# Attention: two steps' scores back to back on TensorE, and sigmoids ahead of the copies on ScalarE

## What was changed

In every even step TensorE makes the scores of the two steps n+2 and n+3, one after the other; in odd steps it makes none. ScalarE runs one step ahead with its sigmoids: those of step n+1 come before the copies of block n-7. Products, sizes and buffers stay as they were.

```diff
@@ -1364,8 +1364,10 @@
                     turn_block(n - LAG)
                 if 0 <= n - LAG - 1 < N:
                     apply(n - LAG - 1)
-                if 0 <= n + 2 < N:
-                    scores(n + 2)
+                if n % 2 == 0:
+                    for ahead in (n + 2, n + 3):
+                        if ahead < N:
+                            scores(ahead)
 
         def evacuate(eng, copy, m, h, done):
             _, _, first_q, rows = block_of(m)
@@ -1391,9 +1393,9 @@
                     nc.scalar.activation(tile[side(n) % KEEPS][:, :, lo:lo + tn], z[n % 2][:, :, 0:tn], ACT.Sigmoid,
                                          scale=scale).then_inc(done, 1)
 
-            for n in range(N + LAG):
-                if n < N:
-                    sigmoids(n)
+            for n in range(-1, N + LAG):
+                if n + 1 < N:
+                    sigmoids(n + 1)
                 if n >= LAG:
                     for h in range(2):
                         if on_act(n - LAG, h):
```

## The computation

```python
z = jnp.einsum("bqhd,bkhd->bhqk", qb, kb).astype(jnp.float32) * scale
strict = s_pos < t_pos
log_keep = jnp.where(strict, jax.nn.log_sigmoid(-z), 0.0)
after = lax.cumsum(log_keep, axis=3, reverse=True) - log_keep
weights = jnp.where(strict, jnp.exp(jax.nn.log_sigmoid(z) + after), 0.0)
outs.append(jnp.einsum("bhqk,bkhd->bqhd", weights.astype(v.dtype), vb))
```

## The kernel as it stood

| what | before |
|---|---|
| median of three runs | 2917.6 us |
| span of the profiled execution | 2911.8 us |
| TensorE busy in 1900 to 2100 us | 196.09 of 200 us, clock 1.00 |
| VectorE busy there | 173.18 us |
| ScalarE busy there | 154.12 us |
| GpSimd busy there | 123.75 us |

### Profiler output for the unedited kernel

The page is one execution under the profiler, slowest core; times in us unless marked ns, Lnnn a source line. Parts: engine busy times, 40 slices in busy tenths (PEclk is TensorE's granted clock), DMA queues, the critical chain, the costliest instruction groups (busy, mean ns, idle before and its releaser), DMA issues. The chain is left out here.

```text
span 2911.8 us, 40289 instructions
## 1 busy us (share of the span) xinstructions
PE 2760.9 (95%) x14914; PEld 2030.5 (70%) x14914; DVE 1510.3 (52%) x1689; ACT 1073.4 (37%) x1590; POOL 980.5 (34%) x700
## 2 busy tenths in 40 slices
PE   4899999999999989998998999999999999689998
PEld 3899999888888866775665555555555555478887
DVE  6111544311000001007997988988889889655554
ACT  5010111111111113111114877878778778422221
POOL 1211112112112100006875665666666666200000
PEclk6999999999999999998998999999999999899999
DMA  3222122232121121114455122121220201343231
GB/s 117 87 109 109 66 81 71 90 134 108 65 86 65 65 80 58 45 51 106 126 135 162 39 79 70 41 81 59 59 88 26 92 25 39 120 137 95 87 101 43
DMA packets 165314, 239.97 MB, mean 82 GB/s; under 512 B 11152, under 2 KB 117904, under 8 KB 157504
## 3 DMA queue, kind: packets, MB, share of 16 engines
q1 hardware_dynamic: 163456, 238.25, 25.4%
q10 hardware_dynamic: 1728, 0.03, 0.0%
HBM read 141.49 MB, written 96.76 MB: 82 GB/s over the span
## 5 line engine op out<-in xcount | busy, mean ns | idle before, releaser
L1464 POOL TENSOR_TENSOR a_w<-a_beta,a_rest 128x1024 f32<-128x1024 f32 (+2 forms) x320 | 560.7, 1752 | 352.9 <-DVE a_rest L1421 207.1
L373 PE MATMUL f_acc<-ut_hi,f_w_hi 128*128 128x512 f32 (+2 forms) x1568 | 582.2, 371 | 14.6 <-POOL f_w_lo L358 14.6
L373 PE MATMUL f_acc<-ut_lo,f_w_hi 128*128 128x512 f32 (+2 forms) x1568 | 584.4, 373 | 0.0
L373 PE MATMUL f_acc<-ut_hi,f_w_lo 128*128 128x512 f32 (+2 forms) x1568 | 582.9, 372 | 0.0
L1421 DVE TENSOR_TENSOR_SCAN a_rest<-a_keep,a_rest,a_ones 128x513 f32<-128x513 f32 x384 | 469.8, 1261 | 10.8 <-ACT a_keep L1391 10.8
L1341 PE MATMUL a_turn<-a_ident,a_w 128*128 128x128 f32 (+1 forms) x2432 | 342.7, 279 | 7.3 <-DVE a_wt L1375 6.1
L1356 PE MATMUL a_o<-a_wt,a_v 128*64 128x512 f32 (+3 forms) x1408 | 338.5, 559 | 8.9 <-DVE a_out L1431 8.9
L355 POOL TENSOR_TENSOR f_w_hi<-f_stage,f_zero 128x1024 fp32r<-128x1024 f32 x44 | 83.3, 1894 | 769.9 <-DMA f_stage<-in_w_blocks 769.9
L373 PEld LDWEIGHTS f_acc<-ut_hi,f_w_hi 128*128 128x128 f32 x1568 | 294.9, 188 | 50.8 <-issue 15.2
L1341 PEld LDWEIGHTS a_turn<-a_ident,a_w 128*128 128x128 f32 (+1 forms) x2432 | 256.5, 140 | 91.5 <-issue 65.8
L373 PEld LDWEIGHTS f_acc<-ut_lo,f_w_hi 128*128 128x128 f32 x1568 | 294.9, 188 | 34.8
(11 more groups left out here) (172 smaller groups left out, 3412.5 us busy)
## 6 DMA issues: line engine op xcount, KB each, us to landing
f_stage<-in_w_blocks SPq DMA_DIRECT2D x44, 512.0 KB, 5.5
scratch_gate<-f_row_a SPq DMA_DIRECT2D x16, 1024.0 KB, 4.6
o_g<-scratch_mixed SPq DMA_DIRECT2D x32, 512.0 KB, 5.4
scratch_xbc<-f_row_a SPq DMA_DIRECT2D x12, 1032.0 KB, 4.7
s_xc<-scratch_xbc SPq DMA_DIRECT2D x16, 768.0 KB, 5.4
scratch_k_hi<-f_row_a SPq DMA_DIRECT2D x8, 1032.0 KB, 3.9
scratch_k_lo<-f_row_b SPq DMA_DIRECT2D x8, 1032.0 KB, 6.9
n_xin<-in_x SPq DMA_DIRECT2D x16, 512.0 KB, 3.5
```

What stands on the lines that cost most here:

```text
L373: last = nc.tensor.matmul(acc[c][:, 0:tn], w[s][:, k, :], u[:, k, t0:t0 + tn], start=(k == 0 and u is ut_hi and w is w_hi), stop=(k == KB ...
L1464: nc.gpsimd.tensor_tensor(w[r % AS][:, :, 0:tn], beta[r % KEEPS][:, :, 0:tn], rest[r % RS][:, :, 1:tn + 1], ALU.mult).then_inc(w_ready, 1)
```

## On the chip

New time over old: 1.0073, so slower.

The changed kernel takes 2938.4 us against 2917.5 us: 21 us slower, a ratio of 1.0073 with an interval of 1.0058 to 1.0087. The profiled execution's span went from 2911.8 to 2937.4 us.

What follows compares the result with a forecast made beforehand. TensorE was taken as the attention's bound. Pairing the scores was to save 30 us, half was taken off for waits, and about 14 us remained: 2904 us, with a range of 2884 to 2926.

Steps and rivals of the forecast that it cites:

- TensorE as the bound: In the attention TensorE sets the pace, busy for 196.09 of 200 us, its groups following one another without a wait.
- one entry and one exit in place of two: On TensorE, entering and leaving the scores lose about 0.11 us each; pairing saves at best 0.22 us per pair of steps.
- The diagonal pairs: Diagonal steps, 20 of 44, end in a mask product, so 80 pairs save the entry alone, 0.11 us each.
- the 30 us that the forecast set as the gain before any wait: TensorE's saving in the scores over 176 pairs: about 96 x 0.22 + 80 x 0.11 = 30 us.
- Half of 30: Taken off the 30 us gain for TensorE stalls when VectorE's 0.65 us copy is caught behind a scan; about 14 us remain.
- The deadline of ScalarE: Before the next turn, ScalarE fits scores (about 1.0 us), two sigmoids (about 1.0 each) and a 0.59 us copy into 3.6 us.
- Which is why the sigmoids go first: ScalarE makes a step's sigmoids ahead of the copies, because its work before the next turn is only just in time.
- The strongest way to the other side: VectorE's copies miss the short window in most pairs by 0.3 us: 53 us lost, 2940 us; chance of slower 0.24.

## Afterwards

### Why the prediction was wrong

The forecast was 2904 us, faster; it came out at 2938.4 us, 21 us slower than the 2917.5 us before. The main cause: with the scores in pairs, every second turn has only an apply between it and the turn before, and around the diagonal, where a turn and an apply are short, the copies of the turned weights are not done by then, since ScalarE makes them behind a step's sigmoids. At 48 such places, 16 of each of three kinds of short block, the time from the apply to the next turn grew by 16 x (0.83 + 0.36 + 0.68) = 30 us, while the pairs gave back only 6.5 us in the scores. ScalarE is not alone in it: with its lateness taken away at 42 of the 48 places the kernel (with a fourth beta buffer, 2936.4 us) got back only 7 us, since VectorE's copies of the other head then came late.

- **TensorE as the bound, and one entry and one exit in place of two: right for full steps.** The second step's scores follow after 0.23 us where leaving the scores for a turn takes 0.33, and their first product takes 0.23 where it took 0.34. Some 16 us were saved where a full step comes first in its pair (88 full pairs, and 8 with a diagonal step second), where 21 were counted for 96 full pairs.
- **The diagonal pairs were to give back the entry alone, 0.11 us each, 9 us in all: wrong in sign.** A mask product stands between the two scores of such a pair. From it to scores takes 0.22 us, to a turn 0.12, and the scores' first product takes as long behind a mask as behind an apply (0.34 us at 512 columns). The time behind mask products rose from 20.6 to 29.6 us. So the 30 us that the forecast set as the gain before any wait came to 6.5. (Half of 30 is 15 and not the 14 that it carried on; that 1 us decides nothing.)
- **The deadline of ScalarE, "some 3.6 us behind 3.6 us of TensorE's work: just in time": the step that failed.** This is the time that ScalarE has to make the sigmoids of a step and a copy before the next turn overwrites the buffer. It was worked out for a full step alone, and there it held: a full apply is followed by the turn after 1.02 us, and by scores after 1.01 before the change. At the diagonal a turn and an apply together can take 0.9 us (0.31 and 0.58 for the 16 rows and 256 columns), while the sigmoid ahead of the copy keeps its 1.0 us, as it belongs to a full step eight blocks later. The waits were put at half of 30 us, for VectorE's sake; ScalarE's alone were 26.7 us.
- **"Which is why the sigmoids go first" was right against the old order, and hid the price.** The pairs with the old order took 3043.7 us, since the scores then waited 101.6 us for sigmoids. The new order without the pairs took 2927.3 us, 9 us more than before, and already waits 48 times for ScalarE's copies. With the copies of all short blocks and of the block behind each put first, 128 in all, the time rose to 2976.3 us: the turns' wait fell to 0.2 us and the scores' rose to 59.1. Of this, 39.1 us was waiting for sigmoids behind copies that had not been late, and 7.7 us for sigmoids behind the 48 that had. ScalarE takes its work in the order written, and in no order tried do both turns and scores get theirs in time. The Trainium skill (TensorE: Matmul & The Clock Gate, Architectural detail) says that ScalarE's and VectorE's queues are strictly first in, first out; the traces agree: one copy of 0.24 us began 1.07 us after its turn was done, and 0.11 us before the end of the 1.02 us sigmoid ahead of it.
- **The strongest way to the other side, VectorE's copies missing the short window, at 2940 us: nearly the time, but by chance, with another engine in front.** It was summed as 0.3 us at most of 176 pairs for VectorE's copies; the loss came at 48 places. After the change TensorE waited 1.8 us for VectorE's copies and 26.7 for ScalarE's. With four beta buffers, and the sigmoid ahead of 42 of the late copies cut to one column, ScalarE's wait went from 21.2 to 2.6 us, and VectorE's from 2.4 to 15.7. The time fell by 7 us only, from 2936.4 to 2929.5. The same cut in the kernel before gave 2916.1 us, no change. So the copies of both heads come late in the pairs, and ScalarE's is only the last of two. Summed from each block's start to the next, what that kernel still loses stands in the turns, 18.4 us (353.1 against 334.7 us before), and behind the applies, 6.5 us, against 10.6 us won in the scores.

The beta buffers were not it: a fourth took away the 49.6 us that ScalarE waited for GpSimd and moved the time by 2 us. Still open is what the pairs would take with VectorE's waits gone as well, and with only the 48 late copies put ahead of the sigmoids. A second PSUM buffer for the turn was to show part of it, but making room for it slowed the scans, and nothing else was tried.

### What to carry to other kernels

Putting two like blocks together on a saturated engine saves the switch between them, but it also takes away the work that hid the turnaround of a single buffer elsewhere; count that turnaround for the shortest blocks, with whatever stands ahead in the other engine's queue, and not for the usual block. When one wait ends last, ask how close the second is before counting the first as a gain: here 20.6 us taken away behind the applies, by cutting ScalarE's sigmoids short, came back as 15.6 us inside the turns, where VectorE's copies were next. Price a saved switch by the neighbours that the new order makes, since a mask product between two groups can cost what the pairing was to save.

### What the runs showed of the hardware

Where the scan's second operand lies matters, even one column read again and again. With the column of ones in PSUM the 513-column scan took 1260 ns; with it in SBUF the same scan took 1907 ns in the mean, from 1252 to 3023, and GpSimd's product of beta and rest went from 1752 to 2231 ns. The kernel before took 3181.9 us with this and a second buffer for the turn, 265 us more. The two engines hold each other up when they meet: with the ones in SBUF the 24 scans that ran beside no product of GpSimd's still took 1.27 us in the mean, and the 360 that overlapped one took 1.95; with the ones in PSUM the 344 that overlapped one took 1.26. The Trainium skill (SBUF — State Buffer, SBUF: two separate sides) says that VectorE with two inputs in SBUF and GpSimd share a pair of ports, which one instruction takes for its whole length; these runs agree with it.

On TensorE the next group's start depends on the group before it: scores start 0.23 us behind scores, a turn 0.33 us behind scores, scores 0.22 us behind a mask product and a turn 0.12 us behind one.
